# Products with the eight streams' states as 32-wide TensorE tiles of four streams each

## The edit

A token of streams 0 to 3 (tokens 0 to 31 of a head) never needs the states of streams 4 to 7, and the other way round. The change computes only the two halves where token and stream belong together, each with its own 32 tokens and four streams. P and R become four matmuls each (`state_rows`): K = 64, 32 output rows, 256 columns. S becomes two groups of four matmuls (`state_sums`): K = 32, 64 output rows, 256 columns, with the second half's sums in bank 1. The HGRN product keeps its two matmuls of 512 columns, with K = 32 in place of 64 and tile positions (0,0) and (32,0). The masked copies, `own_stream` and `hvb` go from eight streams to four. P and the small `abq` x `vtok` product change places. Line numbers in the changed kernel are 5 to 25 higher.

```diff
-        "mask_b": ((s % CH) // TS) == np.arange(NB)[None, :],
+        "mask_g": ((s % QR) // TS) == np.arange(NB // 2)[None, :],
...
+            def state_rows(bank, a):
+                ssf = ss[:, :, :].rearrange("p b v -> p (b v)")
+                for g in range(2):
+                    for r in (0, CH):
+                        rows = slice(r + g * QR, r + g * QR + QR)
+                        m = pe.matmul(mx[rows, bank, 0:4 * CH], a[r:r + CH, g * QR:g * QR + QR],
+                                      ssf[r:r + CH, g * 4 * CH:(g + 1) * 4 * CH], start=True, stop=True,
+                                      tile_position=(r, rows.start), skip_group_check=True)
+                return m
+            def state_sums(a, b, first):
+                for g in range(2):
+                    for r in (0, CH):
+                        rows = slice(r + g * QR, r + g * QR + QR)
+                        m = pe.matmul(mx[r:r + CH, g, 0:4 * CH], a[rows], b[rows].rearrange("p b v -> p (b v)"),
+                                      start=first, stop=not first, tile_position=(rows.start, r), skip_group_check=True)
+                return m
...
+                by_head(mx[:, 1, 0:CH], abq[:, c, 2, :], vtok[:, c, :])
                 pe.wait_ge(S["ss_loaded"], n * 16 + 16)
-                by_head(mx[:, 0, :], aE[:, c, :], ssf)
-                by_head(mx[:, 1, 0:CH], abq[:, c, 2, :], vtok[:, c, :])\
-                    .then_inc(S["sp_done"], 1)
+                state_rows(0, aE[:, c, :]).then_inc(S["sp_done"], 1)
...
-                by_head(mx[:, 2, :], rE[:, c, :], ssf)
+                state_rows(2, rE[:, c, :])
...
-                by_head(mx[:, 0, :], btok[:, c, :], ub.rearrange("p b v -> p (b v)"), stop=False)
-                by_head(mx[:, 0, :], ktok[:, c, :], vb.rearrange("p b v -> p (b v)"), start=False)\
-                    .then_inc(S["sst_done"], 1)
+                state_sums(btok[:, c, :], ub, True)
+                state_sums(ktok[:, c, :], vb, False).then_inc(S["sst_done"], 1)
...
-                for j in range(2):
-                    m = pe.matmul(mx[:, j, :], kt3[0:CH, 2, :], hvb[0:CH, 4 * j:4 * j + 4, :], start=True, stop=True)
+                for g in range(2):
+                    rows = slice(g * QR, g * QR + QR)
+                    m = pe.matmul(mx[:, g, :], kt3[rows, 2, :], hvb[rows].rearrange("p b v -> p (b v)"), start=True, stop=True,
+                                  tile_position=(rows.start, 0), skip_group_check=True)
...
                 def own_stream(src):
-                    mul(tmpb, streams(src), maskb)
+                    mul(tmpb, own_half(src), maskg)
...
-                tt(ssn[:, :, :], ss[:, :, :], streams(mx[:, 0, :]), ALU.add)
+                tt(ssn[:, :, :].rearrange("p (g b) v -> p g (b v)", g=2), ss[:, :, :].rearrange("p (g b) v -> p g (b v)", g=2),
+                   mx[:, 0:2, 0:4 * CH], ALU.add)
...
-                mul(hvb[0:CH, :, :], vt3[0:CH, 2, :].unsqueeze(1).to_broadcast([CH, NB, P]),
-                    mask_b[0:CH, :].unsqueeze(2).to_broadcast([CH, NB, P])).then_inc(S["hb_ready"], 1)
+                mul(hvb[0:CH, :, :], vt3[0:CH, 2, :].unsqueeze(1).to_broadcast([CH, NB // 2, P]),
+                    mask_g[0:CH, :].unsqueeze(2).to_broadcast([CH, NB // 2, P])).then_inc(S["hb_ready"], 1)
```

More of the change, by code:

```diff
@@ L43 @@
 NCH = T // CH
+QR = CH // 2
 HP = 4
@@ L181, in trunk @@
         stage = const("stage", 6)
-        mask_b, seg_a, seg_b = const("mask_b"), const("seg_a"), const("seg_b")
+        mask_g, seg_a, seg_b = const("mask_g"), const("seg_a"), const("seg_b")
         x, nh = shared("x", KD, T, views=[("nh", (KD, T))])
@@ L255, in streams, with own_half @@
             return v.rearrange("p (b v) -> p b v", b=NB)
-        ub = streams(zsf[:, 0:512])
-        vb, tmpb = streams(hof[:, 0:512]), streams(hof[:, 640:1152])
+        def own_half(v):
+            return v.rearrange("p (b v) -> p b v", b=NB // 2)
+        ub = own_half(zsf[:, 0:256])
+        vb, tmpb = own_half(hof[:, 0:256]), own_half(hof[:, 640:896])
         hq, hf, hk = xs[:, 0, :], xs[:, 1, :], xs[:, 2, :]
@@ L267, in trunk @@
         kt3 = sqf[:, 384:768].rearrange("p (c v) -> p c v", c=3)
-        hvb = streams(sqf[:, 768:1792])
+        hvb = own_half(sqf[:, 768:1280])
         hst = sqf[:, 1792:2048].rearrange("p (b v) -> p b v", b=2)
@@ L854, in rwkv_pair @@
                 c = NCH - 1
-                ssf = ss[:, :, :].rearrange("p b v -> p (b v)")
+                by_head(mx[:, 1, 0:CH], abq[:, c, 2, :], vtok[:, c, :])
                 pe.wait_ge(S["ss_loaded"], n * 16 + 16)
-                by_head(mx[:, 0, :], aE[:, c, :], ssf)
-                by_head(mx[:, 1, 0:CH], abq[:, c, 2, :], vtok[:, c, :])\
-                    .then_inc(S["sp_done"], 1)
+                state_rows(0, aE[:, c, :]).then_inc(S["sp_done"], 1)
                 dense_part(1)
                 pe.wait_ge(S["ye_ready"], n + 1)
-                by_head(mx[:, 2, :], rE[:, c, :], ssf)
+                state_rows(2, rE[:, c, :])
                 dense_part(3)
@@ L1753, in rwkv_pair @@
                 nc.vector.tensor_copy(YE[:, 0:NCH - 1, :], chunks_of(mx[:, 2, 0:TP])).then_inc(S["ye_ready"], 1)
-                maskb = mask_b.unsqueeze(2).to_broadcast([P, NB, CH])
+                maskg = mask_g.unsqueeze(2).to_broadcast([P, NB // 2, CH])
                 def own_stream(src):
-                    mul(tmpb, streams(src), maskb)
+                    mul(tmpb, own_half(src), maskg)
                     fence()
@@ L1764, in rwkv_pair @@
                 dve.wait_ge(S["sp_done"], n + 1)
-                own_stream(mx[:, 0, :])
+                own_stream(mx[:, 0, 0:4 * CH])
                 stt(pn[:, :], mx[:, 1, 0:CH], -1.0, ps1[:, :], ALU.mult, ALU.subtract).then_inc(S["spn_ready"], 1)
@@ L1771, in rwkv_pair @@
                 fence()
-                mul(ub, uu[:, :].unsqueeze(1).to_broadcast([P, NB, CH]), maskb)
-                mul(vb, vtok[:, NCH - 1, :].unsqueeze(1).to_broadcast([P, NB, CH]), maskb)\
+                mul(ub, uu[:, :].unsqueeze(1).to_broadcast([P, NB // 2, CH]), maskg)
+                mul(vb, vtok[:, NCH - 1, :].unsqueeze(1).to_broadcast([P, NB // 2, CH]), maskg)\
                     .then_inc(S["suc_ready"], 1)
                 dve.wait_ge(S["sy_done"], n + 1)
-                own_stream(mx[:, 2, :])
+                own_stream(mx[:, 2, 0:4 * CH])
                 tt(YE[:, NCH - 1, :], mx[:, 3, 0:CH], ps1[:, :], ALU.add).then_inc(S["ye4_ready"], 1)
                 dve.wait_ge(S["sst_done"], n + 1)
-                tt(ssn[:, :, :], ss[:, :, :], streams(mx[:, 0, :]), ALU.add)
+                tt(ssn[:, :, :].rearrange("p (g b) v -> p g (b v)", g=2), ss[:, :, :].rearrange("p (g b) v -> p g (b v)", g=2),
+                   mx[:, 0:2, 0:4 * CH], ALU.add)
                 fence()
```

## What the kernel has to compute

```python
# A: RWKV-7, 8 heads x 64, state s[b, h, v, k] of each stream b
def step(s, inp):
    r_t, w_t, k_t, v_t, kk_t, b_t = inp
    s_kk = jnp.einsum('bhvk,bhk->bhv', s, -kk_t)
    s = s * w_t[:, :, None, :] + s_kk[..., None] * b_t[:, :, None, :] + v_t[..., None] * k_t[:, :, None, :]
    return s, jnp.einsum('bhvk,bhk->bhv', s, r_t)
...
# C: HGRN2, 4 heads x 128, state s[b, h, k, v]
o_inter = jnp.einsum('bhtk,bhkv->bhtv', q_c * jnp.exp(g_cum), s)
...
s = jnp.exp(g_last)[:, :, 0, :, None] * s + jnp.einsum('bhsk,bhsv->bhkv', k_c * jnp.exp(g_last - g_cum), v_c)
```

## The kernel as it stood

| | |
|---|---|
| three runs | 2036.29, 2038.58, 2040.38 us |
| median | 2038.58 us |
| span of the profiled execution, first to last instruction | 2037.9 us |
| busy: PE, PEld | 1990.9 us (98%), 1779.0 us (87%) |
| busy: DVE, ACT, POOL | 1304.6 us (64%), 779.2 us (38%), 84.5 us (4%) |
| mean granted TensorE clock | 0.997 |
| chain that ended last: PE, DVE | 92%, 4% |

### Profiler output for the unedited kernel

One profiled execution on the slowest core, in us unless ns is written; L12 is line 12 of the kernel. 1 busy time (PEld: TensorE's weight loads), 2 busy tenths in 40 slices (PEclk: granted clock), 3 DMA queues, 4 the chain that ended last, 5 costly groups with the idle time before them and its releaser, 6 DMA issues.

```text
span 2037.9 us, 36447 instructions
## 1 busy us (share of the span) xinstructions
PE 1990.9 (98%) x15192; PEld 1779.0 (87%) x15192; DVE 1304.6 (64%) x1997; ACT 779.2 (38%) x932; POOL 84.5 (4%) x164
## 2 busy tenths in 40 slices
PE   7999999999999999999999999999999999999998
PEld 6999988777677798999999999987776778999998
DVE  5776387666467676655377755866665676676644
ACT  4444363322332344333344444623324223443332
POOL 1111000000000000000011100000000000000000
PEclk9999999999999999999999999999999999999999
DMA  6888533343323343444458874333443334434442
GB/s 242 306 299 281 185 110 111 116 128 124 136 107 118 134 166 104 144 144 165 165 191 309 300 245 154 132 109 116 137 136 116 115 114 149 145 106 150 156 159 95
DMA packets 60844, 327.03 MB, mean 160 GB/s; under 512 B 7249, under 2 KB 7441, under 8 KB 34481
## 3 DMA queue, kind: packets, MB, share of 16 engines
q1 hardware_dynamic: 43200, 262.99, 37.5%
q0 software_dynamic: 17520, 62.27, 8.6%
HBM read 290.87 MB, written 34.36 MB: 160 GB/s over the span
## 4 chain that ended last, share of the span: by engine, by line
PE 92%; DVE 4%; ACT 1%; DVEq 1%; DMA 1%; issue 1%; SPq 0%
PE dps L702 45%; PE dps L606 11%; PE dps L556 10%; PE mx L756 9%; PE dps L641 8%; PE mx L923 1%; PE mx L658 1%; PE dps L629 1%; DMA raw<-in_wstream 1%; PE mx L939 1%; PE mx L976 1%; PE mx L953 1%; DVE tmp L1791 1%; DVE rs L1483 1%; PE mx L556 1%; DVE ho L1425 1%
## 5 line engine op out<-in xcount | busy, mean ns | idle before, releaser
L1053 ACT ACTIVATE whi<-raw 128x2048 fp32r<-128x2048 f32 (+1 forms) x144 | 269.2, 1869 | 487.3 <-PE dps L702 470.3
L702 PE MATMUL dps<-uh,whi 128*128 128x320 f32 x1408 | 430.2, 306 | 19.8 <-DVE wlo L1422 15.1
L1422 DVE TENSOR_TENSOR wlo<-raw,whi 128x2048 fp32r<-128x2048 f32 x136 | 311.7, 2292 | 209.0 <-ACT whi L1053 203.9
L702 PE MATMUL dps<-uh,wlo 128*128 128x320 f32 x1408 | 434.3, 308 | 0.0
L702 PE MATMUL dps<-ul,whi 128*128 128x320 f32 x1408 | 433.0, 307 | 0.0
L702 PEld LDWEIGHTS dps<-uh,whi 128*128 128x128 f32 x1408 | 264.8, 188 | 25.2 <-issue 18.5
L702 PEld LDWEIGHTS dps<-uh,wlo 128*128 128x128 f32 x1408 | 264.9, 188 | 0.0
L702 PEld LDWEIGHTS dps<-ul,whi 128*128 128x128 f32 x1408 | 264.0, 187 | 0.6
L606 PE MATMUL dps<-u,raw 128*128 128x320 f32 x768 | 235.7, 444 | 0.0
L702 PE MATMUL dps<-hfh,whi 128*128 128x320 f32 x704 | 220.4, 313 | 0.0
L702 PE MATMUL dps<-hfh,wlo 128*128 128x320 f32 x704 | 217.6, 309 | 0.0
(11 more groups left out here) (295 smaller groups left out, 3191.0 us busy)
## 6 DMA issues: line engine op xcount, KB each, us to landing
raw<-in_wstream SPq DMA_DIRECT2D x198, 1024.0 KB, 4.8
u<-in_wstream POOLq DMA_DIRECT2D x44, 512.0 KB, 7.0
split_store<-wha POOLq DMA_DIRECT2D x44, 512.0 KB, 7.5
raw<-in_wstream SPq DMA_DIRECT2D x44, 512.0 KB, 4.1
parts<-split_store SPq DMA_DIRECT2D x44, 512.0 KB, 5.2
hs<-in_st_hgrn POOLq DMA_DIRECT2D x8, 512.0 KB, 5.7
out_o_hgrn<-hs POOLq DMA_DIRECT2D x8, 512.0 KB, 2.9
out_yT<-x SPq DMA_DIRECT2D x2, 1280.0 KB, 4.5
```

What stands on the lines that cost most here:

```text
L702: m = pe.matmul(dps[:, 2 * half + c, 0:T], w[:, k, c * P:(c + 1) * P], v[:, k0 + k, :], start=first and k == 0 and i == 0, stop=last and k ...
L1053: return nc.scalar.activation(out, in_, f, **kw)
L1422: return nc.vector.tensor_tensor(out, a, b, op)
```

## Measured

New time over old: 0.9905, so faster.

The changed kernel takes 2018.78 us (median of four runs, 2017.47 to 2020.93) against 2037.43 us before (four runs, 2035.74 to 2040.38). The ratio is 0.9905 with a 95% interval of 0.9893 to 0.9917. Forecast were 2020.5 us, in a range of 2015 to 2031, from the case that all four tiles of a group run side by side.

What follows compares the result with a forecast made beforehand. PE, busy 98% of the span, bounds the kernel. Savings 6.9 (P, R) + 6.9 (S) + 6.9 (HGRN) + 1.6 (wait) less costs 2.4 and 1.8 make 18.1 us: forecast 2020.5 us, range 2015 to 2031.

Steps and rivals of the forecast that it cites:

- the case that all four tiles of a group run side by side: P, R, S: four tiles overlap fully, 0.43 us a group in place of 0.86; 2020.5 us, chance 0.57.
- The groups of four: P and R, 256 columns on four tiles: 0.43 us a group, 6.9 us saved; S by the same arithmetic 6.9.
- The estimate from the Trainium skill's page: Groups at 77% of the ideal: 0.56 us each, counted saving about a third lower, time near 2027 us.
- The rival in which tiles on the same rows take turns: P and R gain nothing; S, HGRN and the wait before S save 11.2 us: 2027.4 us, chance 0.22.
- the case without overlap: No overlap beyond today's two tiles; added shapes and loads cost 2.6 us net: 2041.2 us, chance 0.12.
- Changes of shape and loads: Costs on PE: 16 more shape changes at 0.15 us, 2.4; weight loads 1.0 in pairs, 0.8 in HGRN.
- The wait before S: PE's 0.26 us wait for DVE's masked copy goes in six pairs of eight: 1.6 us saved.
- `own_stream`: Halving this DVE work only adds slack, since PE reaches `ye4_ready` after DVE is through; no gain or cost.
- the clock as full in all 40 slices: PE's granted clock was read as full throughout the profile before the change.
- The swap of the small product with P: Putting `abq` x `vtok` ahead of P only moves 0.12 us from one side to the other; counted at nothing.
- The chain from the mean to the next pair: Mean, reciprocal, next pair's first product: 8.4 us, not shortened but shifting with the mean, keeping PE's earlier savings.
- The dense weights: Their transfer still lands before PE's first use, with 1.3 us of cover remaining.

Runs made afterwards that it cites:

- `turns`: Changed kernel with the second half of P, R, S and the HGRN product on the first half's tile, its results not computed: 2040.46 us, ratio 1.0012 to before.
- `sums_only`: Kernel before with only S and its masked copies `ub` and `vb` changed; P, R, `own_stream` and HGRN as before: 2032.96 us, ratio 0.9975.
- `dve_wide`: Changed kernel with `ub`, `vb` and the `own_stream` product and sum at 512 columns again on DVE, PE untouched: 2022.11 us, ratio 0.9921 to before.
- `abq_behind`: Changed kernel with the small product `abq` x `vtok` behind P again, as before the change: 2018.3 us, ratio 0.9899 to before.
- `together`: Changed kernel with R right behind P in bank 1, S's second half in bank 2, the mean in bank 3: 2016.73 us, ratio 0.9905 to before.

## Looking back

### Why the prediction was right

**The groups of four.** The step that carried it, 0.43 us for a group where two tiles took 0.86, holds. P to dense takes 0.57 us, of which some 0.11 are the step into dense and some 0.02 the loads, which put the second pass 0.24 us behind the first instead of 0.22. The estimate from the Trainium skill's page "TensorE: Matmul & The Clock Gate", Part 3, Measured speedup vs the span model, of 0.56 us a group and about 2027 us, is not borne out: the second S product starts 0.48 us after the first, loads and all, and R, with the same steps of shape around it as before, became 0.44 us shorter and not 0.30.

**Shared rows.** The rival in which tiles on the same rows take turns is out: four records of P begin within 0.02 us. `turns` shows what turns would have cost if all halves, those of S and HGRN too, took them: 2040.46 us, where the prediction put the case without overlap at 2041.2. The Trainium skill's page "TensorE: Matmul & The Clock Gate", Part 3, The mechanism, has the rule behind it, that a weight load overlaps a running matmul only where its row group differs. For these fp32 tiles the trace does not agree with it: all eight loads of P, of tiles on the same rows too, lie between 361.46 and 361.61, under passes that begin at 361.46. The same section of the Trainium skill also lets a load go ahead into a background weight buffer, and nothing in the trace speaks against that.

**Changes of shape and loads.** The prediction took 2.4 us for 16 changes, 1.0 for loads in the pairs and 0.8 in HGRN, 4.2 in all. Start to start in the first pair, P with `abq` x `vtok` became 0.29 us shorter (1.07 to 0.78) where the columns alone give 0.43: cost 0.14. R became 0.44 shorter: no cost. S with the `sy` products became 0.69 shorter (368.17 to 370.26, and 366.52 to 367.92) where the columns give 0.86: cost 0.17. So 0.31 us a pair, 2.5 in all, loads included, and a head gains 0.85 of 0.86. The 0.15 for a change was right, and the 1.8 for loads was too much: the loads of the other tiles lie under the first tile's pass. These 1.7 us of 4.2 that were not needed account for the distance from the 18.1 us forecast to the 19.7 of the trace.

**The wait before S.** 0.25 us in the first pair (0.49 to 0.24), as put; last pairs of a layer without it, as put.

**`own_stream`.** Here the prediction's sentence was wrong, and that its sum was not is luck: the change carried the remedy with it. The prediction said that halving `own_stream` only adds slack. The slack it used was that of the kernel before; S 0.7 us shorter uses it up. `sums_only` and `dve_wide` show the wait for `ye4_ready` of about 0.2 us a pair that would have taken its place.

**The rest.** The prediction read the clock as full in all 40 slices; it falls for a few microseconds behind the last HGRN head of a layer, which the forecast, a difference, did not need. The swap of the small product with P, put at nothing, saves the 1.1 us of `abq_behind`, without which the changes of shape would have cost 3.6 us and not 2.5. The chain from the mean to the next pair shifts as a whole: from 372.68 to 381.18 before and from 370.33 to 378.83 after, 8.50 us both times. The dense weights were in time; no wait of PE for `parts` appears. The sum of the trace, 12.9 + 6.8 = 19.7 us, stands against 18.1 forecast, 18.7 between the medians of the result, and 19.4 by the ratio.

### What to carry to other kernels

Where a mask throws half of a product away, cutting the product in halves saves nothing by itself; it saves when the halves lie on different tiles of the PE array and start together, and then the whole half. Price every narrow product with the change of tile shape on both sides, 0.1 to 0.2 us each, and put products of one shape next to each other. When a product on PE gets shorter, look again at the DVE work beside it that had slack: its slack was measured against the long product. Before you explain a difference outside of what was changed, read the granted clock of that stretch in both traces.

### What the runs showed of the hardware

Four fp32 tiles of 64 rows by 32 columns start within 0.02 us of each other, also where two of them share rows, and span 0.42 us where a single record lasts 0.40 (the changed kernel, P); tiles of 32 rows by 64 columns that share columns span 0.45 (S). Two 512-column matmuls on 32 rows each take 1.06 us to the next dense matmul side by side and 1.91 us on the same rows (`turns`). A change between two narrow tile shapes cost 0.14 us (`abq_behind`), and leaving out a way from dense into a narrow shape and back 0.32 us (`together`). The granted clock of PE fell to half behind the last HGRN head of a layer in some executions and not in others, with the same sixteen 8-column matmuls ahead of it; from these to the next run of dense matmuls it took 5.74 us where it fell and 4.04 where it did not.
